# Eight-kilobyte expert pieces in slot pairs, and shared page evacuations ahead of the Gelu, in a decoder step

### What does this kernel compute?

```python
def compress(rows, pe, w1, w2):            # 32 rows to one, for keys and for values
    r = rows.reshape(bt, tc // CMP_BLOCK, CMP_BLOCK, KV_HEADS, HEAD_DIM) + pe[None, None, :, None, :]
    hid = jax.nn.gelu(jnp.einsum('bnjhd,jde->bnhe', r, w1))
    return jnp.einsum('bnhe,ef->bnhf', hid, w2)
...
def hier_moe(h, w_rg, b_rg, w_re, b_re, w_gate, w_up, w_down):
    ...                                    # top group, two experts in it, of 32
    hid = jax.nn.silu(jnp.einsum('nd,edf->nef', x, w_gate)) * jnp.einsum('nd,edf->nef', x, w_up)
    y = jnp.einsum('nef,efd->nd', hid * gate[..., None].astype(hid.dtype), w_down)
```

### What does the change do?

Compression: the page transposes rotate through four banks of PSUM, not two, and ScalarE copies out the odd pages, VectorE the even ones. The position term is no longer added to the pages: it becomes one more column (the 289th) of the hidden product, and its result the bias of the Gelu. TensorE turns the pages of the values before it waits for the Gelu of the keys. `w1` of the values is loaded in two halves, the first after half of the hidden product of the keys. ScalarE rounds the first half of the query stage's rows ahead of the second Gelu, and the second product of the values is done after the first chunk of the query stage. The stores of new keys and values and the exchange of the gates move from ScalarE's to SyncE's DMA queue, between the first and the later query weights.

Experts: pieces 0 to 3 become gate and up of the first 8 rows per partition, and of the last 8, with one transfer each. Two slots form a pair, `gate_up` waits for a whole pair and releases a whole pair.

```diff
+        pairs = [rounded(f"pair{n}", [P, 2, 2, PIECE], SP0 + 4 * PIECE * n) for n in range(2)]
+        split = [pairs[n // 2][:, n % 2] for n in range(4)]
...
             def load_piece(e, q, done):
                 if q < 4:
-                    for c, view in enumerate((wg, wu)):
-                        sp.dma_start(staging[q][:, c * 4 * ED:(c + 1) * 4 * ED],
-                                     view[:, ds(e, 1), 4 * q:4 * q + 4].rearrange("p a k f -> p (a k f)")).then_inc(done, 16)
+                    half = 8 * (q // 2)
+                    sp.dma_start(staging[q], (wg, wu)[q % 2][:, ds(e, 1), half:half + 8].rearrange("p a k f -> p (a k f)")).then_inc(done, 16)
...
-            def gate_up(x, bank, slot0, lo, n, done, pieces=range(4)):
+            def gate_up(x, bank, slot0, lo, n, done, halves=range(2)):
                 out = ps[:, bank].rearrange("p (c f) -> p c f", c=2)
-                for q in pieces:
-                    pe.wait_ge(lo, n + (q + 1))
-                    w = split[(slot0 + q) % 4].rearrange("p h (c k f) -> p h k c f", c=2, k=4)
-                    for k in range(4):
...
-                    ins.then_inc(done, 1)
+                for half in halves:
+                    pe.wait_ge(lo, n + (2 * half + 2))
+                    w = pairs[(slot0 // 2 + half) % 2][:].rearrange("p c h (k f) -> p h k c f", k=8)
+                    for k in range(8):
+                        both = x[:, 8 * half + k].rearrange("p h c -> p (h c)")
+                        M(out, both, w[:, 0, k], start=(half == 0 and k == 0), stop=False)
+                        ins = M(out, both, w[:, 1, k], start=False, stop=(half == 1 and k == 7))
+                    ins.then_inc(done, 2)
...
# ScalarE, compression
+            for n in range(2):
+                def pages(i, n=n):
+                    for b in range(1, PB, 2):
+                        act.wait_ge(s.page_T, n * PAGES + (i * PB + (b + 1)))
+                        nc.scalar.copy(rowsT[:, :, ds(i * (PB * 16) + b * 16, 16)],
+                                       ps[:, 4 + b % 4].rearrange("p (a j) -> p j a", j=CB)).then_inc(s.page_ev_act, 1)
...
+                if n == 1:
+                    x_rounded(hq_hi, hT, 0)
+                nc.scalar.copy(pe_b[:, n:n + 1], ps[:, hid_bank[n], ALL_ROWS:ALL_ROWS + 1]).then_inc(s.page_ev_act, 1)
...
+                A(dst[:, :, 0], src[:, :, 0], ACT.Gelu_apprx_tanh, bias=pe_b[:, n:n + 1])
+                A(dst[:, :, 1], src[:, :, 1], ACT.Gelu_apprx_tanh, bias=pe_b[:, n:n + 1]).then_inc(s.cmp_hid, 1)
...
# VectorE, compression
-                    for b in range(PB):
+                V.tensor_copy(rowsT[:, :, ALL_ROWS], peT[:, n])
+                    for b in range(0, PB, 2):
...
# TensorE, compression, after the page loop
+                if n == 1:
+                    pe.wait_ge(s.w_aux_in, 32)
+                    pe.wait_ge(s.cmp_hid, 1)
+                    M(ps[:, 0, 0:288], w2[:, 0], hidcT[:, 0], start=True, stop=True).then_inc(s.kc_full, 1)
+                pe.wait_ge(s.w1_in, 16 + 32 * n)
                 for j in range(CB):
-                    ins = M(ps[:, n, 0:288], w1[:, j, :], rowsT[:, j, :], start=(j == 0), stop=(j == CB - 1))
-                ins.then_inc(s.cmp_hid_full, 1)
-                pe.wait_ge(s.cmp_hid, n + 1)
+                    ins = M(ps[:, hid_bank[n], 0:ALL_ROWS + 1], w1[:, j, :], rowsT[:, j, :], start=(j == 0), stop=(j == CB - 1))
```

More of the change, by code:

```diff
@@ L217, in build @@
         ring = mem[:, W0:W0 + 4 * 8 * 256].rearrange("p (s k c) -> p s k c", s=4, k=8)
-        rowsT = mem[:, U0:U0 + 18 * 512].rearrange("p (j n) -> p j n", j=CB)
+        ALL_ROWS = NSEQ * KVH * NCB
+        rowsT = mem[:, U0:U0 + CB * (ALL_ROWS + 1)].rearrange("p (j n) -> p j n", j=CB)
         w1 = mem[:, Q0:Q0 + CB * P].rearrange("p (j e) -> p j e", j=CB)
@@ L241, in build @@
         SP0 = K0
-        split = [rounded(f"split{n}", [P, 2, PIECE], SP0 + 2 * PIECE * n) for n in range(4)]
+        pairs = [rounded(f"pair{n}", [P, 2, 2, PIECE], SP0 + 4 * PIECE * n) for n in range(2)]
+        split = [pairs[n // 2][:, n % 2] for n in range(4)]
         y_sb = mem[:, SP0 + 8 * PIECE:SP0 + 8 * PIECE + D // 2]
@@ L282, in build @@
         peT = sb("peT", [P, 2, CB])
+        pe_b = sb("pe_b", [P, 2])
         w2 = sb("w2", [P, 2, P])
@@ L295, in build @@
         turn_banks = ((6, 7), (2, 5))
+        hid_bank = (2, 5)
         kcT = sb("kcT", [P, NSEQ * KVH * NCB])
@@ L387, in build @@
         for n in ("x_in consts_in small_in_in w_aux_in w1_in cols_turned ln_in ws_in ptab_in "
-                  "page_in0 page_in1 page_in2 page_in3 kx_in0 kx_in1 vx_in0 vx_in1 gate_out gate_in h2_out yp_in0 yp_in1 yp_in2 "
+                  "page_in0 page_in1 page_in2 page_in3 kx_in0 kx_in1 vx_in0 vx_in1 gate_in h2_out yp_in0 yp_in1 yp_in2 "
                   "stores_a stores_g stores_s "
@@ L393, in build @@
                   "kv_ev_act kv_ev_dve br_full br_done gates_done roped kT_ready "
-                  "page_T page_ev cmp_hid_full cmp_hid kc_full kc_ready vc_full vc_ready "
+                  "page_T page_ev page_ev_act cmp_hid_full cmp_hid kc_full kc_ready vc_full vc_ready "
                   "q_ev_act q_ev_dve rot_full rot_done q_ready "
@@ L478, in _ @@
             stream(0, KV_IT, w_view, C_KV)
-            stream(IT_Q, Q_IT, w_view, C_Q)
+            stream(IT_Q, 1, w_view, C_Q)
+            sp.wait_ge(s.roped, 1)
+            for br, (op, os) in enumerate(((o_kcp, o_kcs), (o_vcp, o_vcs), (o_ksp, o_kss), (o_vsp, o_vss), (o_kwp, None), (o_vwp, None))):
+                sp.dma_start(op[0, 0].rearrange("(t p) h d -> p t (h d)", p=P), kv[:, 0:2, br * KVC:(br + 1) * KVC]).then_inc(s.stores_a, 16)
+                if os is not None:
+                    sp.dma_start(os[0].rearrange("b t h d -> (b t) (h d)"), kv[0:NS, 2, br * KVC:(br + 1) * KVC]).then_inc(s.stores_a, 16)
+                else:
+                    dst = (o_kws, o_vws)[br - 4]
+                    for b in range(DB):
+                        sp.dma_start(dst[0, b, PAST - DT:PAST].rearrange("t h d -> t (h d)"),
+                                      kv[b * DT:(b + 1) * DT, 2, br * KVC:(br + 1) * KVC]).then_inc(s.stores_a, 16)
+            sp.wait_ge(s.gates_done, 1)
+            sp.dma_start(gate_d, gbr[0:NS, 2].rearrange("p h c -> p (h c)")).then_inc(s.gate_in, 16)
+            sp.wait_ge(s.gate_in, 16)
+            for h in range(NH):
+                sp.dma_start(gsm[32 * (h // GQ) + h % GQ * DT:32 * (h // GQ) + (h % GQ + 1) * DT], gate_d.rearrange("(b t) (h c) -> t b h c", t=DT, c=3)[:, :, h, :]).then_inc(s.gate_in, 16)
+            stream(IT_Q + 1, Q_IT - 1, w_view, C_Q + 512)
             stream(IT_V, V_IT, w_view, C_V)
@@ L773, in _ @@
                     A(gbr[0:r, t, :, c], ps[0:r, 0, t * 48:(t + 1) * 48].rearrange("p (h c) -> p h c", c=3)[:, :, src], ACT.Sigmoid).then_inc(s.br_done, 1)
[L775 to L799, removed]
             def x_rounded(hi, src, half):
@@ L803, in x_rounded @@
                 nc.scalar.copy(hi[:, k], src[:, k]).then_inc(s.x_hi, 1)
-            act.wait_ge(s.cmp_hid, 2)
+            for n in range(2):
[4 more added lines that the diff above has]
+                                       ps[:, 4 + b % 4].rearrange("p (a j) -> p j a", j=CB)).then_inc(s.page_ev_act, 1)
+                loop(act, None, PAGES // PB, pages)
+                for half in range(2):
+                    act.wait_ge(s.cmp_hid_full, 2 * n + half + 1)
+                    if n == 0:
+                        blocks = slice(CB // 2 * half, CB // 2 * (half + 1))
+                        act.dma_start(w1[:, blocks], a["cmp_w1_v"][0, blocks].rearrange("j d e -> d j e")).then_inc(s.w1_in, 16)
+                if n == 1:
+                    x_rounded(hq_hi, hT, 0)
+                nc.scalar.copy(pe_b[:, n:n + 1], ps[:, hid_bank[n], ALL_ROWS:ALL_ROWS + 1]).then_inc(s.page_ev_act, 1)
+                act.wait_ge(s.page_ev_act, (n + 1) * (PAGES // 2 + 1))
+                src = ps[:, hid_bank[n], 0:288].rearrange("p (s g h k) -> p s g h k", s=NSEQ, g=2, h=KVH)
+                dst = hidcT[:, n].rearrange("p (s h g k) -> p s g h k", s=NSEQ, g=2, h=KVH)
+                A(dst[:, :, 0], src[:, :, 0], ACT.Gelu_apprx_tanh, bias=pe_b[:, n:n + 1])
+                A(dst[:, :, 1], src[:, :, 1], ACT.Gelu_apprx_tanh, bias=pe_b[:, n:n + 1]).then_inc(s.cmp_hid, 1)
             for half in range(2):
-                x_rounded(hq_hi, hT, half)
+                if half:
+                    x_rounded(hq_hi, hT, half)
                 round_slot(ring_hi, half, 16 * (IT_Q + 1))
@@ L982, in _ @@
             act.wait_ge(s.w_used, 4 * IT_END)
-            round_weights(0, 0, piece_sems[0], 32, s.hi_done)
-            round_weights(1, 1, piece_sems[1], 32, s.hi_done)
+            round_weights(0, 0, piece_sems[0], 16, s.hi_done)
+            round_weights(1, 1, piece_sems[1], 16, s.hi_done)
             for t in range(3):
@@ L1009, in piece_hi @@
                 act.wait_ge(s.piece_used, n - 3)
```

(85 more changed lines are left out.)

### Where does the old version spend its time?

The page is one execution under the profiler, slowest core; times in us unless marked ns, Lnnn a source line. Parts: engine busy times, 40 slices in busy tenths (PEclk is TensorE's granted clock), DMA queues, the critical chain, the costliest instruction groups (busy, mean ns, idle before and its releaser), DMA issues.

```text
span 2043.2 us, 32567 instructions
## 1 busy us (share of the span) xinstructions
PE 1813.1 (89%) x12423; PEld 1611.7 (79%) x12423; DVE 1173.8 (57%) x1202; ACT 917.1 (45%) x1027; POOL 260.1 (13%) x246
## 2 busy tenths in 40 slices
PE   3999788989879999899999998995799999999981
PEld 3999667978669999899999998994576766666661
DVE  4342425547653465633344444336698988888874
ACT  4332003315343333233343333332588887877872
POOL 1000110010250000000000000000243323332230
PEclk8999698979989999999999998995899999999995
DMA  6544727440366445255555555552699999999974
GB/s 199 164 163 147 223 87 261 144 144 0 117 186 208 148 141 164 88 165 165 164 165 165 165 165 174 161 213 100 230 397 400 392 372 383 378 368 381 380 279 165
DMA packets 230204, 434.75 MB, mean 213 GB/s; under 512 B 18384, under 2 KB 174544, under 8 KB 218832
## 3 DMA queue, kind: packets, MB, share of 16 engines
q1 hardware_dynamic: 205792, 372.28, 51.7%
q0 software_dynamic: 16336, 47.01, 7.6%
q10 hardware_dynamic: 8000, 14.40, 2.2%
HBM read 432.44 MB, written 33.56 MB: 228 GB/s over the span
## 4 chain that ended last, share of the span: by engine, by line
PE 63%; DMA 20%; DVE 9%; ACT 5%; issue 2%; SPq 1%; POOLq 0%; POOL 0%; ACTq 0%; DVEq 0%
DMA mem<-in_w_up 16%; PE ps L1812 16%; PE ps L1813 16%; PE ps L1814 16%; DVE split L1562 4%; ACT split L979 3%; PE ps L1862 2%; PE ps L1907 1%; PE ps L1797 1%; PE ps L2180 1%; PE ps L1762 1%; PE ps L2181 1%; PE ps L1921 1%; DMA mem<-ypair_d 1%; DMA mem<-in_w_in 1%
## 5 line engine op out<-in xcount | busy, mean ns | idle before, releaser
L1562 DVE TENSOR_TENSOR split<-mem,split 128x2048 fp32r<-128x2048 f32 x192 | 436.9, 2289 | 67.6 <-ACT split L979 65.6
L979 ACT CAST split<-mem 128x2048 fp32r<-128x2048 f32 x192 | 365.2, 1911 | 95.2 <-DMA mem<-in_w_up 47.6
L1149 DVE TENSOR_TENSOR ring_lo<-mem,ring_hi 128x2048 fp32r<-128x2048 f32 x78 | 178.4, 2292 | 230.2 <-ACT ring_hi L738 228.9
L1814 PE MATMUL ps<-h_hi,ring_lo 128*128 128x288 f32 x1024 | 303.7, 297 | 0.0
L738 ACT CAST ring_hi<-mem 128x2048 fp32r<-128x2048 f32 x78 | 148.3, 1906 | 338.3 <-DMA mem<-in_w_in 258.5
L1814 PE MATMUL ps<-u_lo,ring_lo 128*128 128x288 f32 x896 | 265.8, 297 | 0.0
L2180 PE MATMUL ps<-split,xgT 128*128 128x512 f32 x512 | 208.0, 406 | 15.4 <-DVE xgT L1676 15.2
L2181 PE MATMUL ps<-split,xgT 128*128 128x512 f32 x512 | 201.2, 393 | 0.0
L1814 PEld LDWEIGHTS ps<-h_hi,ring_lo 128*128 128x128 f32 x1024 | 194.1, 190 | 0.0
L1812 PE MATMUL ps<-u_lo,ring_hi 128*128 128x288 f32 x608 | 182.8, 301 | 11.7 <-DVE ring_lo L1149 11.5
L1814 PEld LDWEIGHTS ps<-u_lo,ring_lo 128*128 128x128 f32 x896 | 169.9, 190 | 0.0
(11 more groups left out here) (385 smaller groups left out, 3880.1 us busy)
## 6 DMA issues: line engine op xcount, KB each, us to landing
mem<-in_w_in SPq DMA_DIRECT2D x104, 1024.0 KB, 5.0
mem<-in_w_gate SPq DMA_DIRECT2D x128, 512.0 KB, 6.1
mem<-in_w_up SPq DMA_DIRECT2D x128, 512.0 KB, 12.0
mem<-in_w_down SPq DMA_DIRECT2D x64, 1024.0 KB, 12.7
mem<-in_w_pa SPq DMA_DIRECT2D x16, 1024.0 KB, 5.4
mem<-in_w_pb SPq DMA_DIRECT2D x16, 1024.0 KB, 5.4
mem<-in_w_o SPq DMA_DIRECT2D x16, 1024.0 KB, 5.4
xt<-in_cache_k_cmp POOLq DMA_DIRECT2D x16, 256.0 KB, 3.6
```

What stands on the lines that cost most here:

```text
L979: nc.scalar.copy(split[slot][:, 0], staging[q]).then_inc(done, 1)
L1149: ins = V.tensor_tensor(ring_lo[:, u, k], ring[:, u, k], hi[:].bitcast(F32), ALU.subtract)
L1562: V.tensor_tensor(split[slot][:, 1], staging[q], split[slot][:, 0].bitcast(F32), ALU.subtract).then_inc(done, 1)
L1814: ins = M(out, ring_lo[:, u, k, cols], hi[:, x, :], start=False, stop=(x == KT - 1))
```

### How long did it take before?

| what | value |
| --- | --- |
| median of 3 runs | 2045.92 us (2044.58 to 2056.5) |
| profiled execution | 2044.82 us, span 2043.2 us |
| TensorE busy | 1813.1 us (89%) |
| VectorE busy | 1173.8 us (57%) |
| ScalarE busy | 917.1 us (45%) |
| DMA | 434.75 MB, mean 213 GB/s |
| chain that ended last | PE 63%, DMA 20%, DVE 9%, ACT 5% |

### Did it help?

New time over old: 0.9945, so faster.

The changed kernel takes 2036.34 us (median of 19 runs, 2031.02 to 2051.25), the kernel before 2045.17 us in the same series (19 runs). The ratio is 0.9945, with a 95% interval of 0.9927 to 0.9962: faster by half a per cent.

The account below looks back on a forecast made before the run. The prediction took the DMA engines to set the pace in the expert stage, at 378 GB/s. It summed 2046 - 9 (experts) - 3.5 (compression) = 2033.5 and predicted 2033 us, 2017 to 2043 in 8 of 10 cases.

Parts of the forecast that it names:

- Experts, 9 us forecast: Expert stage: 8 KB in place of 4 KB packets cut 10.33 to 9.94 us per expert; 0.3 us counted for each of 31.
- The way to a slower kernel: pairs released late: Expert stage: slot pairs released only after both pieces are used hold up ScalarE and VectorE; 2064 us, slower by over 1% 0.07.
- The condition I had set: Expert stage: the kernel ends slower if ScalarE and VectorE are held up 0.7 us per expert beyond the old period.
- Compression, 3.5 us forecast: Compression stage: TensorE goes straight from the first hidden product into the value pages; net gain 3 to 4 us.
- the loads of the value pages: Compression stage: the chain of value page transposes and the page loads depending on them moves ahead by 3.3 us.
- the first page loop: Compression stage: this loop was to gain about 1 us.
- The sum: Whole kernel: 2046 us less 9 for the experts and 3.5 for compression gives 2033.5 us.
- the price that I had counted: Key product, value product and the later first cast were to give back about 1 us.

### Why was the prediction right, and which step of it failed?

The forecast was 2033 us, and the kernel took 2036.34 us against 2045.17 us before. **The main cause is the rate of DMA in the expert stage: packets of 8 KB in place of 4 KB raised it from 378 to 391 GB/s, and the stage from the first gather to the last scatter went from 573.1 to 564.7 us.** Put alone into the old kernel, the expert part took the stage to 564.3 us and the kernel to 2036.65 us (ratio 0.9962). With the rest of the change kept and only the packets back at 4 KB the stage took 576.3 us, and the kernel was level with the one before (ratio 1.0005).

- *Experts, 9 us forecast.* Right in cause; that the size came out too, at 8.5 us, is in part luck. I had taken DMA to set the pace of all 31 experts and counted 0.3 us for each, from two stretches of 2 us (422 GB/s with 8 KB packets, 406 without). In fact the last 21 distances from expert to expert shrank by 0.61 us each, 12.9 us together, twice my count; over the nine distances before them the old kernel needed only 16.4 us each, and the new one lost 2.7 us in all; and 1.9 us more were lost before the first fold (the product that joins the halves of an expert's hidden rows) and after the last. That it is the size of the packets and not the smaller number of transfers is shown by a run with six transfers per expert but 4 KB packets: 375 GB/s, 582.2 us.
- *The way to a slower kernel: pairs released late.* The mechanism is real. ScalarE waited 58.3 us in 360 us for TensorE to release a pair, against 2.0 us for a slot before. In the old kernel, experts 3 to 6 follow each other at 15.9 us (the distance of their folds); there ScalarE waited 5.4 us for TensorE and 1.9 us for DMA in 64 us. In the new one only the last two experts are closer than 16.6 us. That floor comes from the pairs: the first experts keep 16.6 to 16.7 us with 4 KB packets as well. Where DMA is the limit, the old kernel needs 17.4 us (its last 21 distances), so a floor of 16.7 us loses nothing against it there. But it caps the gain: the new kernel's last 21 distances are 16.8 us, and its ScalarE waits 5.3 us for DMA in those 360 us in place of 66.4 us. So 391 GB/s is in large part what the pairs let DMA move; what 8 KB packets could bring with slots released singly wasn't tried. The condition I had set, a hold-up of 0.7 us beyond the period of before, isn't met.
- *Compression, 3.5 us forecast.* This is the step that failed. The stage itself does shrink, by 3.9 us (83.74 to 79.85), at about the same granted clock (0.83 and 0.82): the loads of the value pages were issued 3.1 us sooner, against 3.3 forecast, while the first page loop gained 0.3 us (20.75 to 20.43) and not 1. The sum let the query stage move with it, less about 1 us for what is moved into it. Instead the query stage grew by 3.7 us (125.20 to 128.89), and 0.2 us of the gain is left. Two copies of the window state, 8.26 MB, begin at the second Gelu and keep the DMA engines busy until the second query weights have landed; the sum had put this wait at nothing. The change moved a cast of 2.11 us ahead of that Gelu, so although the hidden product of the values ended 3.0 us sooner, the copies began only 0.53 us sooner. The weights were asked for 3.1 us sooner and landed 0.3 us sooner. With the copies moved behind the query stage in both kernels, weights land 5.1 us after issue, and the new query stage (121.89 us) is 1.0 us longer than the old one (120.87 us), the price that I had counted. That the copies, issued ahead of the cast, would have kept the gain wasn't tried; nor do the times show that it reaches the end of the kernel once the copies are gone.
- The row that gave it away was in the trace of the kernel before: on the chain that ended last, query weights issued at 326.54 us took 13.14 us to land. I read the chain for the stage that was changed and not for the wait behind it.

### What carries over to other kernels?

When a stage gets shorter, follow the chain on to the next wait for a DMA: if what holds that DMA up doesn't start sooner as well, the gain ends there. Where DMA set the pace, contiguous runs of 8 KB in place of 4 KB were worth at least 3% of the rate. A coarser release of buffers did no harm there only because its own period (16.7 us) stayed below that of DMA before (17.4 us); where DMA wasn't the limit it cost time, and it caps what faster loads can bring. Before adding up a gain per expert, see whether what sets the pace is the same from the first expert to the last. An output copy that nobody waits for belongs in a stretch in which DMA has room: moving these two behind the query stage shortened that stage, in the profiles, by 7.0 us in the changed kernel (128.89 to 121.89) and by 4.3 us in the old one (125.20 to 120.87), and the old kernel took 0.9937 of its time (0.9911 to 0.9962).

### What was not expected of the hardware?

Two transfers of 64 partitions each, in place of one of 128, with the same bytes and the same 8 KB packets, brought DMA from 391 to 211 GB/s and the kernel to 2449.75 us, though the DMA engines showed as busy as ever (share 1.02). A busy share near 1 thus doesn't mean that as many bytes move as can.

The step from 4 to 8 KB packets was worth more than two short stretches of the old kernel suggested. There 406 GB/s without 8 KB packets stood beside 422 GB/s with them, which made 0.39 us per expert; where DMA had been the limit it was 0.61 us, and over 360 us 378 became 391 GB/s, though DMA was no longer the only limit and only gate and up, two thirds of the weights, had changed. The Trainium skill ("DMA: Bandwidth & Descriptors", section "Why small descriptors are slow (HBM only)") names a fixed cost of about 3 cycles per packet beside one cycle for 32 bytes; an estimate from that page is 131/128 against 259/256 cycles, 1.2%, for the packets that changed. The traces agree in direction, and show 3.4% for all traffic; why it is more stays open.

TensorE's granted clock differed between executions of the same code: in the old compression stage the hidden product of the keys took 17.96 us at 0.88, a mix of 1.2 and 2.4 GHz, and 15.79 us at full clock in another execution. In the first, the clock was 0.75 over the product's first 9 us and 1.00 over the rest; in the 13 us before, TensorE had been busy for 8.53 us, with gaps between the pages, at 0.65. In the second, with TensorE busy for 7.44 of the 12 us before, the clock there was 0.86 already. Why it rose sooner isn't known. With it the compression stage went from 83.74 to 80.43 us, nearly as much as by the change (3.9 us).
